# A 127-unit weight stream and its last stages: a new order of ring slots, of attention scores, of gelus and of the last down products

## The chip, the cores and the metric

The kernel runs on the 8 cores of one Trainium2 chip. Every core runs the same program on its own 32 columns of a 64-column grid and returns 8 of them; nothing passes between the cores. The metric is device time in microseconds of the slowest core. Engines are named as in the profile: PE is TensorE (matmuls), PEld its weight loads, DVE is VectorE, ACT ScalarE, POOL GpSimd, SP SyncE, which here only issues DMAs.

## The reference, cut to what matters

Two transformer blocks follow each other. All of the change lies in the last part of the second: neighbourhood attention, its output product, and a convolutional feed-forward.

```python
q = rms_norm_2(split_heads(h @ w_q), q_gain); k = rms_norm_2(split_heads(h @ w_k), k_gain); v = split_heads(h @ w_v)
kc = rms_norm_2(split_heads(hc @ w_k), k_gain); vc = split_heads(hc @ w_v)
x = x + g1 * (neighbourhood_attention(q, k, v, kc, vc, rpb) @ w_o)      # 16 heads of 64
...
def conv_ffn(h, w_up, conv_w, conv_b, w_down):                            # D = 1024, D_FF = 2816
    a, g = jnp.split(h @ w_up, 2, axis=-1)
    return (a * jax.nn.gelu(dwconv_centred(g, conv_w, conv_b), approximate=False)) @ w_down
x = x + g2 * conv_ffn(modulate(rms_norm_2(x, norm2), sh2, sc2), ...)
```

## The kernel before

**Weights.** All weights come as 127 units (`UNITS`), nearly all of them 128x2048 floats (1 MiB), which SP loads one after the other, in that order, with `load(n)`. SP takes its instructions strictly in order: `load(n)` first waits until the slot that unit n goes into is free, then issues one DMA, and only then comes to unit n+1. Up to `na_v` 3 (unit 89) the units go round three slots, `raw[0]` to `raw[2]`. Units marked as split are cut there by ACT into a high part (`whi`) and by DVE into a low part (`wlo`), in three buffer pairs. From unit 90 (`_from`) on no unit is split any more, other memory comes free, and the units go round a ring of 17 slots (`_ring`). Slots 3 to 8 lie on the `whi`/`wlo` pairs; 9 and 10 on the attention values `nv`, 11 on scratch of the head norms, 12 to 14 on the bias table `tab` and the queries, 15 on `h_hi`/`h_lo`, 16 on buffers of an earlier product with `w_mod` (`own_w`, read by DVE, loaded by POOL).

```python
_ring = [(_from + _j) % RAW_SLOTS for _j in range(RAW_SLOTS)] + LATE_RING
for _n in range(len(UNITS)):
    _s = _n % RAW_SLOTS if _n < _from else _ring[(_n - _from) % len(_ring)]
    SLOT_BEFORE.append(_last.get(_s))
```

`SLOT_BEFORE[n]` is the unit that had the slot before. If there is one, `load(n)` waits until PE is done with it (`pe_done`) or, for a split unit, until its low part is made (`w_lo`). For the first use of a late slot it waits for a fixed event: slots 3 to 8, 15 and 16 for the end of `na_v` 3 on PE, slots 9 to 14 for the first attention output product (`x_new`).

**The units at the end** are, in order: `na_v` 3, four `na_o` (attention output), two `nup` (first features of the feed-forward), twenty `wide` (five blocks of 512 features, four units each) and eleven `ndown`: 37 units after `na_v` 3.

**Attention.** After `na_scores(0)` PE makes `na_v(3)`, then the scores of heads 2 and 3. For each pair p of heads it then transposes the probabilities, makes the scores of pair p+2, and multiplies with the values (`na_values`). DVE adds the bias and takes the maximum (`na_max`, L1441), ACT takes the exponential (`na_exp`, L912), DVE divides (`na_norm`), PE transposes (L1952), ACT copies to SBUF (`na_probs`, L921), and ACT copies the result (`na_out`, L928). In the last two pairs `first_na_o` (L1978) starts the output product.

**Feed-forward.** For block b PE runs `own_tokens_part(b, range(4))`, `turn(b - 1)`, `own_tokens_part(b, range(4, 8))` (L2014; the second part uses the block's second and fourth unit), and `halo_tokens_part(b)` (L2022). `turn(b)` transposes the block's result, 4 tiles of 128 features, into four places in PSUM (L2036, L2037); before its third tile it waits until DVE has used the last tile of the block before (`fn_done`). ACT copies each tile's gate (`turned_gate`), DVE convolves (`conv`, L1500 to L1506, then `gated`, L1518, one feature tile later), ACT makes the gelu between them (L967). ACT also copies the next block's results out of PSUM (`ag_copy`, `halo_copy`) for the next turn.

**Down and end.** `ndown` i (L2058) multiplies two feature tiles with the 1024 output columns into one bank, 64 partitions for each half. Then ACT and DVE copy the sum to `yt`, PE transposes it, DVE adds gate and residual (L1536) and SP writes four pieces out.

Of the kernel before, what the change touches and what calls it, by code (L numbers as in the profile page):

```python
# [114 lines left out]
LATE_RING = [3, 4, 5, 6, 7, 8, 15, 16, 9, 10, 11, 12, 13, 14]  # L115
# [3 lines left out]
_ring = [(_from + _j) % RAW_SLOTS for _j in range(RAW_SLOTS)] + LATE_RING  # L119
# [34 lines left out]
OUT_ORDER = (0, 2, 1, 3)  # L154


def program(nc, t, out):
    ctx = ExitStack()
    with ctx:
# [201 lines left out]
        def landed(n):  # L361
# [39 lines left out]
        hf_done, nt_done, gs_done, gc_step, gl_done, fn_done, yt_done, yt_ps = (sem(n) for n in (  # L401
            "hf_done", "nt_done", "gs_done", "gc_step", "gl_done", "fn_done", "yt_done", "yt_ps"))
        y_done, y_out = sem("y_done"), sem("y_out")
# [31 lines left out]
        def na_score_bank(h):  # L435

            return (2 * slot("na_v", 3) if h // 2 % 2 else 4) + h % 2

        def na_turned_bank(h):

            return 2 * slot("na_o", 0) + 1 if h % 2 else 6
# [122 lines left out]
        def _(act):  # L564
# [366 lines left out]
            na_exp(0)  # L931
            na_exp(1)
            na_v(3)
            na_exp(2)
            na_exp(3)
# [80 lines left out]

            act.wait_ge(*done("ndown", FT // 2 - 1))
            act.activation(yt[0:64, :], ps[0:64, 0, :], ACT.Copy).then_inc(yt_done, 1)
# [3 lines left out]
        def _(dve):  # L1022
# [507 lines left out]
            dve.wait_ge(*done("ndown", FT // 2 - 1))  # L1530
            v_.tensor_copy(yt[64:P, :], ps[64:P, 0, :]).then_inc(yt_done, 1)
            for p in OUT_ORDER:
                dve.wait_ge(yt_ps, p % 2 + 1)
# [10 lines left out]
        def _(pe):  # L1544
# [359 lines left out]
            def na_v(i, to_sum=None):  # L1904
# [3 lines left out]
                token_unit("na_v", i, chunks, arrive=lambda k: head_sums(*to_sum) if k == 2 and to_sum else None)  # L1908
# [20 lines left out]
            def na_scores(p):  # L1929
# [4 lines left out]
                if p == 1:  # L1934

                    pe.wait_ge(nv_done, 4)
# [7 lines left out]
            def na_transpose(h):  # L1944
                pe.wait_ge(ns_norm, h + 1)
                if h == 1:

                    pe.wait_ge(nv_done, 3)
# [20 lines left out]
            na_v(3)  # L1969
            na_scores(1)  # L1970
# [11 lines left out]
            for p in range(NA_HEADS // 2):  # L1982
                na_transpose(2 * p)
                na_transpose(2 * p + 1)
                if 2 * p + 4 < NA_HEADS:
                    na_scores(p + 2)
                else:
# [61 lines left out]

            for i in range(FT // 2):  # L2050
# [3 lines left out]
                for k in (2 * i, 2 * i + 1):  # L2054
                    pe.wait_ge(fn_done, k + 1)
                    for half in range(2):
                        at = D * (k - 2 * i) + 512 * half
                        last = mm(ps[64 * half:64 * half + 64, 0, :], fn[:, k, :], w[:, at:at + 512],  # L2058
                                  start=k == 0, stop=k == FT - 1, skip_group_check=True)
                last.then_inc(pe_done, 1)  # L2060

            pe.wait_ge(yt_done, 2)
            for c in range(4):
                last = nc.tensor.transpose(ps[:, 4 + c // 2, P * c:P * c + P], yt[:, P * c:P * c + P], ident)
                if c % 2:
                    last.then_inc(yt_ps, 1)
# [126 lines left out]
```

## Time and profile before

| | us |
|---|---|
| median of 3 runs | 818.59 (817.42 to 875.53) |
| the profiled execution, its own time | 814.32 |
| its span, slowest core (core 0) | 812.5 |
| spans of the 8 cores | 803.9 to 812.5 (core 1: 807.2) |
| PE busy of that span | 778.8 (96%) |
| mean granted PE clock by core | 0.984 to 0.987 |

The span is what the trace covers; the execution's own time is 1.8 us longer. The profiled execution is some 4 us below the median of the runs; the sum is made against it and carried over to the median as a difference.

### The profile page before, as it was taken

To read this page: it belongs to the slowest core of one execution; us is meant where nothing else is said; L and a number is where in the kernel's file an instruction comes from. 1 tells how busy PE (TensorE), PEld (TensorE's weight loads), DVE (VectorE), ACT (ScalarE), POOL (GpSimd) and SP (SyncE) were. 2 spreads that over 40 slices of the span, in tenths; PEclk is the share of its full clock that TensorE was granted. 3 is DMA by queue.
4 is the path that set the end of the run, shared out by engine and by line. 5 is a ranking of instruction groups with operands and counts; after the bars stand their busy time and mean duration, and the time that the engine had idled before them with its cause. 6 is when DMAs were issued, how large, how long until landed. Compare 5 with 4: busy or idle time off the path is not lost.

```text
span 812.5 us, 13936 instructions; the slowest of 8 cores (803.9 to 812.5 us)
## 1 busy us (share of the span) xinstructions
PE 778.8 (96%) x5802; PEld 699.2 (86%) x5802; DVE 501.6 (62%) x785; ACT 374.2 (46%) x599; POOL 127.9 (16%) x116
## 2 busy tenths in 40 slices
PE   6999999999999999999999999999999898999887
PEld 5899999999999999999999999999989895853332
DVE  4745776454677474777877777888475427335351
ACT  4856444554864634445445444446243217342220
POOL 0000000000632000023545641114511100000000
PEclk8999999999999999999999999999999999999979
DMA  8843333334446774456877678865387728699950
GB/s 243 291 156 104 137 124 107 152 104 154 159 159 213 236 227 176 156 191 226 261 256 240 225 216 283 278 212 169 118 269 239 283 103 279 243 322 345 348 224 14
DMA packets 28671, 167.44 MB, mean 206 GB/s; under 512 B 3184, under 2 KB 3824, under 8 KB 12528
## 3 DMA queue, kind: packets, MB, share of 16 engines
q1 hardware_dynamic: 20160, 135.51, 49.4%
q10 hardware_dynamic: 4896, 16.62, 6.1%
q0 software_dynamic: 3552, 14.42, 5.7%
q8 instruction: 46, 0.75, 0.4%
q14 instruction: 17, 0.14, 0.1%
HBM read 166.28 MB, written 0.26 MB: 205 GB/s over the span
## 4 chain that ended last, share of the span: by engine, by line
PE 75%; DMA 12%; POOL 4%; DVE 4%; issue 3%; ACT 2%; ACTq 0%; DVEq 0%; POOLq 0%
PE ps L1549 18%; PE ps L1551 18%; PE ps L1550 18%; DMA own_w<-w_mod 6%; PE ps L2014 5%; PE ps L2058 3%; PE ps L1602 2%; DMA cb<-cb 2%; POOL tab L554 2%; PE ps L1723 2%; PE ps L1746 1%; DMA tab<-rpb 1%; PE ps L2022 1%; POOL hm_lo L525 1%; DVE own_junk L1415 1%
## 5 line engine op out<-in xcount | busy, mean ns | idle before, releaser
L1027 DVE TENSOR_TENSOR w_lo<-w_raw,w_hi 128x2048 fp32r<-128x2048 f32 (+3 forms) x90 | 197.7, 2197 | 96.0 <-ACT w_hi L579 88.1
L579 ACT ACTIVATE w_hi<-w_raw 128x2048 fp32r<-128x2048 f32 (+1 forms) x84 | 158.5, 1888 | 87.2 <-PE ps L1551 75.9
L1549 PE MATMUL ps<-xf_hi,w_hi 128*128 128x256 f32 x352 | 99.7, 283 | 0.4 <-DVE ft L1309 0.4
L1551 PE MATMUL ps<-xf_hi,w_lo 128*128 128x256 f32 x352 | 99.7, 283 | 0.0
L1550 PE MATMUL ps<-xf_lo,w_hi 128*128 128x256 f32 x352 | 98.7, 280 | 0.0
L1549 PE MATMUL ps<-xg_hi,w_hi 128*128 128x256 f32 (+1 forms) x256 | 74.2, 290 | 0.0
L1550 PE MATMUL ps<-xg_lo,w_hi 128*128 128x256 f32 (+1 forms) x256 | 73.8, 288 | 0.0
L1551 PE MATMUL ps<-xg_hi,w_lo 128*128 128x256 f32 (+1 forms) x256 | 73.6, 287 | 0.0
L1550 PEld LDWEIGHTS ps<-xf_lo,w_hi 128*128 128x128 f32 x352 | 67.0, 190 | 0.0
L1549 PEld LDWEIGHTS ps<-xf_hi,w_hi 128*128 128x128 f32 x352 | 66.1, 188 | 0.6 <-issue 0.6
L539 POOL TENSOR_TENSOR a_lo<-ff,a_hi 128x256 fp32r<-128x256 f32 x22 | 55.4, 2517 | 66.9 <-ACT a_hi L835 66.9
L1551 PEld LDWEIGHTS ps<-xf_hi,w_lo 128*128 128x128 f32 x352 | 65.9, 187 | 0.0
L1549 PE MATMUL ps<-a_hi,w_hi 128*128 128x256 f32 x176 | 49.9, 284 | 0.0
L1551 PE MATMUL ps<-a_hi,w_lo 128*128 128x256 f32 x176 | 49.8, 283 | 0.0
L1550 PE MATMUL ps<-a_lo,w_hi 128*128 128x256 f32 x176 | 49.4, 280 | 0.0
L1549 PEld LDWEIGHTS ps<-xg_hi,w_hi 128*128 128x128 f32 x256 | 48.3, 189 | 0.3
L1550 PEld LDWEIGHTS ps<-xg_lo,w_hi 128*128 128x128 f32 x256 | 48.3, 188 | 0.0
L1551 PEld LDWEIGHTS ps<-xg_hi,w_lo 128*128 128x128 f32 x256 | 48.2, 188 | 0.0
L1415 DVE CUSTOM_DVE_ANT_0 own_junk<-own_w,cb 128x1024 bf16<-128x1024 f32 x21 | 25.7, 1223 | 33.0 <-DMA own_w<-w_mod 32.9
L2014 PE MATMUL ps<-w_raw,hs_own 128*64 128x512 f32 x160 | 42.1, 678 | 0.0
L1223 DVE CUSTOM_DVE_ANT_0 mod_junk<-wm,cb 128x1024 bf16<-128x1024 f32 x32 | 40.5, 1266 | 0.4
L832 ACT ACTIVATE fs<-ft 128x256 f32<-128x256 f32 x22 | 9.2, 419 | 60.2 <-DVE ft L1309 60.2
(354 smaller groups left out, 2078.5 us busy)
## 6 DMA issues: line engine op xcount, KB each, us to landing
w_raw<-w SPq DMA_DIRECT2D x121, 1024.0 KB, 6.7
wm<-w_mod ACTq DMA_DIRECT2D x27, 512.0 KB, 5.3
own_w<-w_mod POOLq DMA_DIRECT2D x21, 512.0 KB, 5.9
w_raw<-w SPq DMA_DIRECT2D x4, 768.0 KB, 5.8
xall<-xall ACTq DMA_DIRECT2D x5, 256.0 KB, 10.0
tab<-rpb POOLq DMA_DIRECT2D x1, 1280.0 KB, 10.6
cst<-cst SPq DMA_DIRECT2D x1, 1188.0 KB, 17.5
x<-x SPq DMA_DIRECT2D x1, 1088.0 KB, 22.4
```

The costliest lines, as they stand in the source:

```text
L539: pool.tensor_tensor(a_lo[:, i, :], ff[:, i % 2, :], a_hi[:, i, :].bitcast(F32), ALU.subtract).then_inc(a_l, 1)
L554: pool.tensor_tensor(tab[:, h, :], cst[0:T2, C_WIN:C_WIN + T1], tab[:, h, :], ALU.subtract).then_inc(tab_done, 1)
L579: act.activation(whi[j % SPLIT_SLOTS][:, 0:cols], raw[SLOT[n]][:, 0:cols], ACT.Copy).then_inc(w_hi, 1)
L1027: return v_.tensor_tensor(to, full, high.bitcast(F32), ALU.subtract)
L1223: v_.tensor_tensor_reduce(out=(mod_junk if j < MOD_FIRST else down_junk)[:, :], in0=wm[:, b % 2, :], in1=cb[vector][:, :], scale=1.0, scal ...
L1415: v_.tensor_tensor_reduce(out=own_junk[:, :], in0=own_w[m % OWN_RING][:, :], in1=cb[0][:, :], scale=1.0, scalar=0.0, op0=ALU.mult, op1=ALU ...
L1549: mm(o, w_h, x_h, start=first, stop=False, **kw)
L1550: mm(o, w_h, x_l, start=False, stop=False, **kw)
L1551: return mm(o, w_l, x_h, start=False, stop=last, **kw)
L1602: last = mm(o[:, m, :], w[:, 256 * k + P * m:256 * k + P * m + P], x[:, k, :], start=k == 0 and m == 0, stop=k == KT - 1, skip_group_check ...
L2014: last = mm(ps[64 * part:64 * part + 64, ag_bank(b), :], hs_own[:, k, :], wide_weights(b, part, k), start=k == 0, stop=k == KT - 1, skip_g ...
L2058: last = mm(ps[64 * half:64 * half + 64, 0, :], fn[:, k, :], w[:, at:at + 512], start=k == 0, stop=k == FT - 1, skip_group_check=True)
```

## The change

It has four parts.

- **Ring slots.** The ring after `na_v` 3 is written out anew, and each late slot gets a wait of its own.
- **Scores.** The scores of heads 2 and 3 are issued inside `na_v(3)`, after three of its eight k steps, into banks that are free then. In the loop over pairs, pair 0 has the scores of pair 2 between its two transposes. ACT runs the first four exponentials before it copies `na_v` 3, and `na_probs` before `na_out`.
- **Gelus and gated product.** ACT runs a block's four gelus in a row and only then copies the next block's results. DVE runs the last gated product of a block ahead of the first convolution of the next.
- **Last down units.** `ndown` works in column pieces of 256 in two banks; the last three units run in two passes, all of the first columns, then all of the second, and `yt` is copied by halves.

```diff
-LATE_RING = [3, 4, 5, 6, 7, 8, 15, 16, 9, 10, 11, 12, 13, 14]
+V_RAW = [INDEX["na_v", i] % RAW_SLOTS for i in range(1, 4)]
+V_PAIR = [[3 + 2 * (ORDINAL[INDEX["na_v", i]] % SPLIT_SLOTS) + h for h in range(2)] for i in range(1, 4)]
+LATE_RING = [V_RAW[0], V_RAW[1], *V_PAIR[0], V_RAW[2], *V_PAIR[1], 16, *V_PAIR[2], 15, 11, 12, 13, 14, 9, 10]
-_ring = [(_from + _j) % RAW_SLOTS for _j in range(RAW_SLOTS)] + LATE_RING
+_ring = LATE_RING
...
-                if before is None and WIDE_SLOTS <= s < LATE_SLOTS:
-                    sp.wait_ge(x_new, X_BEFORE["na_o"] + 1)
-                elif before is None and s >= RAW_SLOTS:
-                    sp.wait_ge(*done("na_v", 3))
-                    if s == ALL_SLOTS - 1:
+                if before is None and s >= RAW_SLOTS:
+                    for v in range(1, 4):
+                        if s in V_PAIR[v - 1]:
+                            sp.wait_ge(*done("na_v", v))
+                    if s == 16:
                         sp.wait_ge(own_done, OWN_BLOCKS)
+                        sp.wait_ge(xr_done, KT)
...
                 elif before is not None and before in ORDINAL:
                     sp.wait_ge(w_lo, ORDINAL[before] + 1)
                 elif before is not None:
                     sp.wait_ge(pe_done, before + 1)
...
             for p in range(NA_HEADS // 2):
+                na_probs(2 * p)
+                na_probs(2 * p + 1)
                 if p:
                     na_out(p - 1)
-                na_probs(2 * p)
-                na_probs(2 * p + 1)
...
-                gelu(i)
-                gelu(i + 1)
+                for c in range(4):
+                    gelu(i + c)
                 if b + 1 < BLOCKS:
                     ag_copy(b + 1)
-                gelu(i + 2)
-                if b + 1 < BLOCKS:
                     halo_copy(b + 1)
-                gelu(i + 3)
...
+                last_of_block = i > OLD_TILES and (i - OLD_TILES) % 4 == 0
+                if last_of_block:
+                    gated(i - 1)
                 conv(i)
-                gated(i - 1)
+                if not last_of_block:
+                    gated(i - 1)
...
             na_scores(0)
-            na_v(3)
-            na_scores(1)
+            na_v(3, scores=lambda: na_scores(1))
...
+            def down_pieces(k, w, col):
+                for half in range(2):
+                    at = D * (k % 2) + 512 * half + 256 * col
+                    last_down[0] = mm(ps[64 * half:64 * half + 64, 2 * col, 0:256], fn[:, k, :], w[:, at:at + 256],
+                                      start=k == 0, stop=k == FT - 1, skip_group_check=True)
             for i in range(FT // 2):
                 n = INDEX["ndown", i]
                 pe.wait_ge(*landed(n))
...
+            for col in range(2):
+                for k in range(2 * LAST_UNITS, FT):
+                    down_pieces(k, raw[SLOT[INDEX["ndown", k // 2]]], col)
+                last_down[0].then_inc(down_done, 1)
```

`LAST_UNITS` is 8, so that units 8, 9 and 10 are the last three. The waits of the other late slots are 15: end of `na_v` 3; 11: head norms and `nv` done; 12 and 13: 7 and 16 maxima taken; 14: 16 scores made; 9 and 10: all values used.

**SP, the loads from `na_v` 3 on.** In these rows the number of `w_raw` is the slot plus 49 (49 is slot 0, 51 slot 2). Before, `na_v` 3, `na_o` 0 to 3, `nup` 0 and 1, then `wide`:

```order
L480 DMA w_raw_51<-w 128x2048 [waits w_lo]
L480 DMA w_raw_49<-w 128x2048 [waits pe_done]
L480 DMA w_raw_50<-w 128x2048 [waits w_lo]
L480 DMA w_raw_51<-w 128x2048 [waits w_lo]
L480 DMA w_raw_52<-w 128x2048 [waits pe_done]
L480 DMA w_raw_53<-w 128x2048 [waits pe_done]
L480 DMA w_raw_54<-w 128x2048 [waits pe_done]
L480 DMA w_raw_55<-w 128x2048 [waits pe_done]
```

The first row is `na_v` 3; the `pe_done` of the second is that of `na_q` 3, those from the fifth row on that of `na_v` 3. Of the kernel after, the same units:

```order
L501 DMA w_raw_51<-w 128x2048 [waits w_lo] x2
L501 DMA w_raw_50<-w 128x2048 [waits w_lo]
L501 DMA w_raw_56<-w 128x2048 [waits pe_done]
L501 DMA w_raw_57<-w 128x2048 [waits pe_done]
L501 DMA w_raw_51<-w 128x2048 [waits pe_done]
L501 DMA w_raw_52<-w 128x2048 [waits pe_done]
L501 DMA w_raw_53<-w 128x2048 [waits pe_done]
L501 DMA w_raw_54<-w 128x2048 [waits pe_done]
```

The first row now holds `na_v` 3 and `na_o` 0 in the same slot 2, and the fifth, `nup` 0, goes into slot 2 again: both `V_RAW[0]` and `V_RAW[2]` are 2 (units 86 and 89 modulo 3), and slot 0 isn't in the ring. The `pe_done` of that fifth row is the end of `na_o` 0; every later load stands behind it.

**PE, the end of `na_v` 3.** L1942 are the scores, L1952 the transposes, L1964 the values. Before:

```order
L1551 MATMUL ps<-w_hi_67,hc_lo 128x256
L1942 MATMUL ps<-nkT,nqT 80x512 [waits nv_done]
L1942 MATMUL ps<-nkT,nqT 80x512
L1952 MATMUL ps<-cst,sc 128x80 [waits ns_norm]
L1952 MATMUL ps<-cst,sc 128x80 x3
L1952 MATMUL ps<-cst,sc 128x80 [waits nv_done,ns_norm]
L1952 MATMUL ps<-cst,sc 128x80 x3
L1942 MATMUL ps<-nkT,nqT 80x512 [waits ns_exp]
```

After (L1575, L1983 and L1973 are the old L1551, L1952 and L1942):

```order
L1575 MATMUL ps<-w_hi_67,hc_lo 128x256
L1983 MATMUL ps<-cst,sc 128x80 [waits ns_norm]
L1983 MATMUL ps<-cst,sc 128x80 x3
L1973 MATMUL ps<-nkT,nqT 80x512 [waits ns_exp]
L1973 MATMUL ps<-nkT,nqT 80x512
L1983 MATMUL ps<-cst,sc 128x80 [waits nv_done,ns_norm]
L1983 MATMUL ps<-cst,sc 128x80 x3
```

The scores of heads 2 and 3, which waited for the copy of `na_v` 3, have gone up into `na_v` 3; those of heads 4 and 5 stand between the first two transposes.

**DVE, where one block of 512 features ends and the next begins.** Before:

```order
L1506 TENSOR_TENSOR gc<-gc,gt 128x64 [waits gc_step]
L1518 TENSOR_TENSOR fn<-ps,gl 128x64 [waits turned,gl_done]
L1500 TENSOR_SCALAR gc<-gs,vec 128x64 [waits gl_done,gs_done]
L1503 SCALAR_TENSOR_TENSOR gt<-gs,vec,cst 128x64 [waits gc_step]
L1506 TENSOR_TENSOR gc<-gc,gt 128x64 [waits gc_step]
```

After:

```order
L1523 TENSOR_TENSOR gc<-gc,gt 128x64 [waits gc_step]
L1535 TENSOR_TENSOR fn<-ps,gl 128x64 [waits turned,gl_done] x2
L1517 TENSOR_SCALAR gc<-gs,vec 128x64 [waits gl_done,gs_done]
L1520 SCALAR_TENSOR_TENSOR gt<-gs,vec,cst 128x64 [waits gc_step]
L1523 TENSOR_TENSOR gc<-gc,gt 128x64 [waits gc_step]
```

Two gated products now stand together at the block's end, and the first convolution of the next block, which needs the next turn (`gs_done`), comes behind both.

## Rows read from the trace of the kernel before

**Rows 1.** Waits from 640 us on: us in total, times, longest.
```profile
PE ps L2036 <- DVE fn L1518: 7.9, 4, 2.0
...
SPq L480 <- DVE xr L1465: 26.4, 2, 26.0
SPq L480 <- PE ps L1551: 17.1, 1, 17.1
```

**Rows 2.** Timeline of PE, blocks: start, duration, line, count, [idle before].
```profile
744.87 0.33 PE L2036 MATMUL ps<-cst,turn_ag 128*128 128x128 f32 x1 [1.98 <-DVE fn L1518]
...
745.54 5.35 PE L2014 MATMUL ps<-w_raw,hs_own 128*64 128x512 f32 x16
750.83 1.92 PE L2022 MATMUL ps<-w_raw,hs_halo 128*32 128x512 f32 x16
752.68 3.65 PE L2014 MATMUL ps<-w_raw,hs_own 128*64 128x512 f32 x16
...
759.93 5.01 PE L2014 MATMUL ps<-w_raw,hs_own 128*64 128x512 f32 x16
...
774.21 6.39 PE L2014 MATMUL ps<-w_raw,hs_own 128*64 128x512 f32 x16
...
786.59 20.78 PE L2058 MATMUL ps<-w_raw,fn 128*64 128x512 f32 x88
```

**Rows 3.** Stretches: length, busy by engine, PE clock, DMA share, GB/s.
```profile
744.80:750.80 6.00, 5.93 (x22) 2.08 (x22) 3.92 (x18) 0.96 (x6) 0.00 (x0) 0.72 0.99 340
750.80:756.80 6.00, 6.00 (x40) 2.02 (x38) 0.22 (x1) 1.66 (x4) 0.00 (x0) 1.00 0.98 345
```

**Rows 4.** Timelines of DVE and PE ahead of `na_v` 3; `own_w` landings, issued at 641.47 and 606.15.
```profile
647.23 1.23 DVE L1415 CUSTOM_DVE_ANT_0 own_junk<-own_w,cb 128x1024 bf16<-128x1024 f32 x1 [1.44 <-DMA own_w<-w_mod]
...
649.12 0.54 PE L1894 MATMUL ps<-q_sq,cst 128*128 128x160 f32 x2 [1.30 <-ACT q_sq L873]
...
own_w<-w_mod POOLq DMA_DIRECT2D x1, 512.0 KB, 5.6
...
own_w<-w_mod POOLq DMA_DIRECT2D x1, 512.0 KB, 4.1
```

**Rows 5.** Timelines of ACT and PE, attention.
```profile
673.71 0.68 ACT L912 ACTIVATE sc<-ps,small 80x512 f32<-80x512 f32 x1 [1.96 <-DVE small L1441]
...
692.39 0.68 ACT L912 ACTIVATE sc<-ps,small 80x512 f32<-80x512 f32 x1 [0.44 <-DVE small L1441]
...
694.21 0.77 ACT L921 ACTIVATE pn<-ps 128x320 f32<-128x320 f32 x2
...
701.23 1.95 PE L1602 MATMUL ps<-no,w_raw 128*128 128x80 f32 x16
```

**Rows 6.** SP's loads, 643 to 655 and 655 to 700 us; landing of those issued at 702.03 and 764.99.
```profile
643.94 9.62 SPq L480 DMA_DIRECT2D w_raw<-w  x3
...
670.72 5.31 SPq L480 DMA_DIRECT2D w_raw<-w  x8
...
w_raw<-w SPq DMA_DIRECT2D x26, 1024.0 KB, 24.7
...
w_raw<-w SPq DMA_DIRECT2D x1, 1024.0 KB, 6.5
...
w_raw<-w SPq DMA_DIRECT2D x1, 1024.0 KB, 19.8
```

**Rows 7.** Bytes moved, 720 to 773 us (core 0, core 1), 776 to 779 (core 0).
```profile
DMA packets 2505, 18.24 MB, mean 344 GB/s; under 512 B 282, under 2 KB 282, under 8 KB 282
...
DMA packets 2484, 18.11 MB, mean 342 GB/s; under 512 B 275, under 2 KB 275, under 8 KB 275
...
DMA packets 170, 1.25 MB, mean 418 GB/s; under 512 B 17, under 2 KB 17, under 8 KB 17
```

**Rows 8.** Timeline of DVE, end.
```profile
807.43 0.69 DVE L1531 COPY yt<-ps 64x512 f32<-64x512 f32 x1 [16.34 <-PE ps L2058]
808.65 1.62 DVE L1536 SCALAR_TENSOR_TENSOR y<-ps,small,xr 128x64 f32<-128x64 f32 x8 [0.53 <-PE ps L2064]
```

More of the change, by code:

```diff
@@ L154 @@
 OUT_ORDER = (0, 2, 1, 3)
+LAST_UNITS = FT // 2 - 3
 def program(nc, t, out):
@@ L435, in na_score_bank @@
         def na_score_bank(h):
-            return (2 * slot("na_v", 3) if h // 2 % 2 else 4) + h % 2
+            return (2 * slot("na_o", 0) if h // 2 == 1 else 2 * slot("na_v", 3) if h // 2 % 2 else 4) + h % 2
         def na_turned_bank(h):
-            return 2 * slot("na_o", 0) + 1 if h % 2 else 6
+            return 2 * slot("na_v", 3) + 1 if h == 1 else 2 * slot("na_o", 0) + 1 if h % 2 else 6
         def ag_bank(b):
@@ L465, in load @@
                 before, s, cols = SLOT_BEFORE[n], SLOT[n], unit_cols(name, i)
-                if before is None and WIDE_SLOTS <= s < LATE_SLOTS:
-                    sp.wait_ge(x_new, X_BEFORE["na_o"] + 1)
-                elif before is None and s >= RAW_SLOTS:
-                    sp.wait_ge(*done("na_v", 3))
-                    if s == ALL_SLOTS - 1:
-                        sp.wait_ge(own_done, OWN_BLOCKS)
+                if before is None and s >= RAW_SLOTS:
[3 more added lines that the diff above has]
+                    if s == 16:
+                        sp.wait_ge(own_done, OWN_BLOCKS)
+                        sp.wait_ge(xr_done, KT)
+                    elif s == 15:
+                        sp.wait_ge(*done("na_v", 3))
+                    elif s == 11:
+                        sp.wait_ge(hn_done, 8)
+                        sp.wait_ge(nv_done, 4)
+                    elif s in (12, 13):
+                        sp.wait_ge(ns_max, 7 if s == 12 else NA_HEADS)
+                    elif s == 14:
+                        sp.wait_ge(ns_ps, NA_HEADS)
+                    elif s in (9, 10):
+                        sp.wait_ge(no_ps, NA_HEADS // 2)
                 elif before is not None and before in ORDINAL:
@@ L929, in na_out @@
                 last.then_inc(no_sb, 1)
-            na_exp(0)
-            na_exp(1)
+            for h in range(4):
+                na_exp(h)
             na_v(3)
-            na_exp(2)
-            na_exp(3)
             for p in range(NA_HEADS // 2):
+                na_probs(2 * p)
+                na_probs(2 * p + 1)
                 if p:
                     na_out(p - 1)
-                na_probs(2 * p)
-                na_probs(2 * p + 1)
                 if 2 * p + 4 < NA_HEADS:
@@ L1007, in _ @@
                     turned_gate(b, c)
-                gelu(i)
-                gelu(i + 1)
+                for c in range(4):
+                    gelu(i + c)
                 if b + 1 < BLOCKS:
                     ag_copy(b + 1)
-                gelu(i + 2)
-                if b + 1 < BLOCKS:
                     halo_copy(b + 1)
-                gelu(i + 3)
-            act.wait_ge(*done("ndown", FT // 2 - 1))
-            act.activation(yt[0:64, :], ps[0:64, 0, :], ACT.Copy).then_inc(yt_done, 1)
+            for col in range(2):
+                act.wait_ge(down_done, col + 1)
+                act.activation(yt[0:64, 256 * col:256 * col + 256], ps[0:64, 2 * col, 0:256], ACT.Copy).then_inc(yt_act, 1)
         @block.vector
@@ L1903, in _, with na_v @@
                     stats("e2", bank(7, T1), acc_e2[:, :], wait=(n_acc["e2"], ACC_AT["e2"] + KT + 1))
-            def na_v(i, to_sum=None):
+            def na_v(i, to_sum=None, scores=None):
                 sources = ((h_hi, h_lo, 0), (h_hi, h_lo, P), (hc_hi, hc_lo, 0), (hc_hi, hc_lo, P))
@@ L1907, in na_v, with arrive @@
                            token_tiles("na_v", i)[:, c, :]) for c, (x, y, at) in enumerate(sources)]
-                token_unit("na_v", i, chunks, arrive=lambda k: head_sums(*to_sum) if k == 2 and to_sum else None)
+                def arrive(k):
+                    if k == 2 and to_sum:
+                        head_sums(*to_sum)
+                    if k == 3 and scores:
+                        scores()
+                token_unit("na_v", i, chunks, arrive=arrive)
             to_sum = None
@@ L1934, in na_scores @@
                 if p == 1:
-                    pe.wait_ge(nv_done, 4)
+                    pe.wait_ge(nv_done, 3)
                 if p >= 2:
@@ L1983, in _ @@
                 na_transpose(2 * p)
+                if p == 0:
+                    na_scores(2)
                 na_transpose(2 * p + 1)
-                if 2 * p + 4 < NA_HEADS:
+                if p and 2 * p + 4 < NA_HEADS:
                     na_scores(p + 2)
-                else:
+                elif p:
                     first_na_o(range(4) if p == NA_HEADS // 2 - 2 else range(4, 6))
@@ L2055, in _ @@
                     pe.wait_ge(fn_done, k + 1)
[L2056 to L2062, printed above, removed]
+                    if i < LAST_UNITS:
+                        for col in range(2):
+                            down_pieces(k, w, col)
+                if i < LAST_UNITS:
+                    last_down[0].then_inc(pe_done, 1)
+            for col in range(2):
+                for k in range(2 * LAST_UNITS, FT):
+                    down_pieces(k, raw[SLOT[INDEX["ndown", k // 2]]], col)
+                last_down[0].then_inc(down_done, 1)
             for c in range(4):
+                if c % 2 == 0:
+                    pe.wait_ge(yt_act, c // 2 + 1)
+                    pe.wait_ge(yt_dve, c // 2 + 1)
                 last = nc.tensor.transpose(ps[:, 4 + c // 2, P * c:P * c + P], yt[:, P * c:P * c + P], ident)
```

15 lines of the change are left out of this document (9 added, 6 removed).

## The prediction

> **What bounds the kernel now.** I read the spans first: core 0 is the slowest with 812.5 us (the table above), and PE is busy for 96% of it, so time goes where PE waits, where its clock falls, or behind its last product. All four edits lie after 640 us, so the waits from there come next. Two kinds matter. PE waits four times, 7.9 us in all, ahead of the third tile of a turn, for a gated product of DVE [rows 1]. And SP, which is never counted as busy, waits 17.1 us for the end of `na_v` 3 and 26.4 us for the first output product [rows 1]: the loads run in two bursts, 8 units from 670.72 and 26 from 702.03 [rows 6]. In the timeline of PE the reader should see what a turn's wait costs beyond itself: after 1.98 us of waiting the next own-token part takes 5.35 us, where the same 16 rows take 3.65 a little later [rows 2]; the granted clock is 0.72 in that stretch and 1.00 in the next [rows 3], so for a time PE ran at the lower of its two levels, 1.2 GHz. No PE wait in this stretch is put down to a weight: the last unit was issued at 764.99, landed 19.8 us later, at 784.8 [rows 6], and the down products ran from 786.59 to 807.4 [rows 2]. The weights had some 20 us to spare. That spare time is what the change spends.
>
> **The ring.** I take the edits in the order of the program, but this one decides, so it comes first. The order of SP's instructions shows slot 2 twice in the new ring: `na_o` 0 goes there, and `nup` 0, four units later, again. `load(nup 0)` therefore waits until PE has finished `na_o` 0, and SP takes nothing out of turn: behind that one wait stand `nup` 0 and 1, all 20 `wide` and all 11 `ndown`, 33 units, whatever their own slots allow. Before, 8 units were issued from 670.72 on [rows 6], which at 3.05 us each (below) had landed by about 697, ahead of the 26 of 702.03. In the new kernel only the four `na_o` units go ahead (about 653.5 us, when the low part of `na_v` 3 is made, for which the third of the three loads from 643.94 waits before the change [rows 6]), and 33 units are left at the end of `na_o` 0. That is 7 units more at about the same point of the program.
>
> What a unit takes: from the first landing of the long burst, 702.03 + 6.5 = 708.5, to the last at 784.8 there are 25 further units in 76.3 us, 3.05 us each [rows 6]. The middle of it ran at 344 GB/s on core 0 and 342 on core 1 [rows 7], again 1.05 MB / 344 = 3.05. At the end, with fewer cores loading, core 0 had 418 GB/s, 2.5 us a unit [rows 7].
>
> The Trainium skill, HBM Reference (section Specifications), says that the two cores of a pair share about 716 GB/s and that one alone measures about 425. By 358 for each, a unit would be 2.93 us, and the last landing below would come 3.8 us earlier; the rows are 4% under that for the pair, and close to it for one alone.
>
> **The start of the burst, T0.** Two edits move the end of `na_o` 0, which was at about 701.4, since the next product starts at 701.23 [rows 5].
> - `na_o` 0's load no longer starts at 643.94 but at about 653 [rows 6], since it now waits for the low part of `na_v` 3. It shared the DMA engines with two `own_w` loads: one of these took 5.6 us, and 4.1 at a quiet time; DVE waited 1.44 us for it and PE 1.30 us behind DVE [rows 4]. I take 1.2 us off (0 to 1.3).
> - Attention: the exponentials of heads 2 and 14 start at 673.71 and 692.39, six pairs apart, 3.11 us a pair [rows 5]. In the new order the pair of heads 2 and 3 runs under `na_v` 3, and the pair 4 and 5 takes its place: a scores step moves into `na_v` 3 and PE is as late by that, the copy of `na_v` 3 and the scores after it then stand where those before did, so heads 4 and 5 start their exponentials at about 673.8. One pair less is 3.0 us. A pair is then a ring of exponential, norm, maximum, without ACT's `na_out` in it, some 0.1 us shorter, 0.5 in five. Against that, `na_out` 5 now stands behind two `na_probs`, 0.77 us [rows 5], and the first output product waits for it. Together 2.6 us (2 to 3.3).
>
> So T0 is 701.4 - 1.2 - 2.6 = 697.6 (696.8 to 699.5).
>
> **The stream against PE.** Unit j of the burst lands at 697.6 + 6.5 + 3.05 j. PE, 3.8 us earlier than before, meets block 0's second half at 719.3 as j = 5 lands (719.4). From there PE needs two halves of 3.65, a halo part of 1.92 and a turn of about 1.0, 10.2 us a block [rows 2], and four units take 12.2. PE now waits for weights 0.6 to 1.6 us at each half. So the four waits of 1.98 that the gelu and DVE edits take away, and most of the slow clock behind them (1.70, 1.36 and 2.74 us in three blocks [rows 2], about 0.7 in the down products: 20.78 against 88 rows of 3.65 / 16 = 0.228), come back as waits for weights. Where these edits hold PE up they are covered by the same stream: all four gelus now stand ahead of the copies that the next turn needs, which shows only at the last turn, with no own-token part ahead of it; there it costs about 1 us, and `ndown` waits for weights anyway.
>
> The last of the eleven `ndown` units is j = 32: 697.6 + 6.5 + 97.6 = **801.7 us**, 17 us later than before. PE without a limit from weights would want it at 786 (worked out with the first rival), so the landing sets the end.
>
> **The end.** The loop waits for all eleven units before it starts the two passes, so the products of the last three, which could have begun as units 8 and 9 landed, all follow the last landing: 24 of the 88 rows, 24 x 0.228 = 5.5 us at full clock. PE has idled some 4 us by then, twice the wait after which the rows show the lower clock, so I add 1.6 us, the size of that loss [rows 2] (0 to 3.5). Behind the last product: before, 807.4 to 812.5, 5.1 us, of it 0.69 for `yt`, 1.62 for the eight results [rows 8]. The halved copy gains nothing here: the first two transposes still follow both passes on PE, and DVE's second copy stands behind the first four results (0.3 + 0.8 + 0.4 + 0.4 + 0.8 = 2.7 to the last result, against 2.8).
>
> **The sum.** 801.7 + 5.5 + 1.6 + 5.1 = 813.9 us of span against 812.5: +1.4, or 815.7 against the execution's own 814.32. On the median of 818.59 that is **820.0**. Its bounds: T0 0.8 earlier or 1.9 later; a unit at 3.00 or 3.15 us (-1.6, +3.2); clock -1.6 or +1.9. Added in part, 814 to 827.
>
> **Rivals.**
> - *The weights keep pace* (faster). If a unit took 2.5 us throughout, as it does for core 0 when others have finished [rows 7], the last would land at 784.1 and PE would bound: 3.8 + 7.9 [rows 1] + 5.8 + 0.7 gained, and about 2.5 given back at the last turn, where PE waits for the copies behind the gelus and its clock falls. 812.5 - 15.7 = 796.8, median 802.9; the last three units would be wanted at 796.8 - 5.1 - 5.5 = 786. Against it: both cores at 344 and 342 for 53 us, and nothing in the change lessens what they load. 5%.
> - *The queue runs dry* (slower). `wide` 15 is the third user of slot 2, after `wide` 11, and waits for the whole of block 2, halo part included. By the sum that ends at 743.8 + 3.65 + 1.92 = 749.3, and an issue into an empty queue lands 6.5 us later [rows 6], 755.8, when the stream itself would bring it, 755.9. From 749.4 on, each microsecond of PE's delay is one for everything behind. The price: waits of 1.3 to 1.5 us in blocks 1 and 2 may bring the lower clock, 1.4 to 2.7 us each [rows 2], partly taken up by the next wait. For it: those waits are near the 1.98 that brought it. Against it: a slow part shortens the wait after it. 2 to 8 us more: 822 to 828. 20%.
> - *The change takes a little* (faster within 2%): passes at full clock and a unit at 3.0: 816 to 812. 10%.
>
> **How the numbers follow.** The forecast has 65%, the rivals 5, 20 and 10. The range 812 to 828 leaves out the first rival and the far ends, less than 2 in 10. A difference of 2%, 16 us, is about what a measurement of this kernel can tell from no change; the gain reaches it only with the first rival at its best, and the loss only if the queue runs dry for over 10 us: 0.04 faster, 0.92 within, 0.04 slower.
>
> **What would show it.** SP issues 4 units near 653 us, none until about 697.6, then many; the last lands near 802. PE waits for a DMA ahead of own-token parts and `ndown` rows; the waits for DVE in the turns are gone. The scores of heads 2 and 3 lie inside `na_v` 3. The down products spread over some 30 us and end near 808 to 809. I am wrong if PE's last product ends before 800, if units land faster than 2.9 us apart, or if SP doesn't stop between 654 and 695.

## The result, and the profile after

The changed kernel takes 825.41 us (median; 822.06 to 901.5), the kernel before 816.48 in the same runs: a ratio of 1.0106, 95% interval 1.0085 to 1.0127. By that ratio it is 8.7 us slower. I had forecast a change of +1.4 us, with +8.7 inside the range but not as the likeliest case. The profiled execution took 822.06 us and was the fastest of its eight; its slowest core is core 3 with a span of 820.3, against 813.9 in my sum and 812.5 before. All rows of the changed kernel are of core 3 unless another core is named. Both medians contain a few executions in which one die ran at a lower clock; the ratios here and below leave them out.

The waits of SP in the changed kernel come first (us in total, times, longest):

```profile
SPq L501 <- PE ps L2008: 42.9, 1, 42.9
...
SPq L501 <- PE ps L2054: 29.7, 2, 28.2
SPq L501 <- DVE w_lo L1044: 22.8, 1, 22.8
```

L2008 is `first_na_o`, the old L1978. SP stops for 42.9 us until `na_o` 0 is done: this is the second use of slot 2. Then 28.2 us in one piece for a halo part (L2054), the third use. In the kernel before, the long stops were 17.1 and 26.0 us [rows 1], with 8 units issued between them. The timeline of SP from 660 us on shows what was left behind the first stop (start, duration, count):

```profile
698.88 78.00 SPq L501 DMA_DIRECT2D w_raw<-w  x33
```

and the DMA view shows the time from issue to landing for the first of these, the 18th and the last (issued at 698.9, 754.1 and 774.1):

```profile
w_raw<-w SPq DMA_DIRECT2D x1, 1024.0 KB, 6.8
...
w_raw<-w SPq DMA_DIRECT2D x1, 1024.0 KB, 7.1
...
w_raw<-w SPq DMA_DIRECT2D x1, 1024.0 KB, 33.7
```

So 33 units stand behind the end of `na_o` 0, where there were 26 [rows 6]; the first lands at 705.7, the last at 807.8. PE's waits and its timeline (start, duration, count, [idle before]) give the other side:

```profile
PE ps L2088 <- DMA w_raw<-w: 11.2, 6, 5.8
PE ps L2046 <- DMA w_raw<-w: 9.1, 7, 2.3
PE ps L2046 <- issue: 2.9, 1, 2.9
PE ps L2008 <- ACT no L949: 1.7, 2, 1.6
PE ps L2111 <- DVE yt L1556: 1.5, 1, 1.5
```

```profile
723.44 3.65 PE L2046 MATMUL ps<-w_raw,hs_own 128*64 128x512 f32 x16 [2.91 <-issue]
...
748.53 3.65 PE L2046 MATMUL ps<-w_raw,hs_own 128*64 128x512 f32 x16 [1.34 <-DMA w_raw<-w]
752.11 1.92 PE L2054 MATMUL ps<-w_raw,hs_halo 128*32 128x512 f32 x16
...
761.34 3.65 PE L2046 MATMUL ps<-w_raw,hs_own 128*64 128x512 f32 x16 [2.28 <-DMA w_raw<-w]
...
781.78 5.40 PE L2088 MATMUL ps<-w_raw,fn 128*64 128x256 f32 x48
...
800.39 1.95 PE L2088 MATMUL ps<-w_raw,fn 128*64 128x256 f32 x16 [1.53 <-DMA w_raw<-w]
808.11 6.90 PE L2088 MATMUL ps<-w_raw,fn 128*64 128x256 f32 x48 [5.77 <-DMA w_raw<-w]
```

The four waits for the gated product [rows 1] are gone, and on this core every own-token part takes 3.65 us (5.01 to 6.39 behind the waits in [rows 2]). In their place stand 20.3 us of waits for weights and one of 2.9 us ("issue") that ends at 723.4, as the sixth of the 33 units lands. The last landing at 807.8 sets the end: 6.90 us for the two passes, then 5.3 to the end of the span.

On other cores of the same execution some parts behind such waits ran at the lower clock (a mean granted clock of 0.67 on core 0 from 736 to 741 us, and of 0.72 on core 7 from 724 to 730). Own-token parts of core 0, and then of core 7:

```profile
722.79 3.65 PE L2046 MATMUL ps<-w_raw,hs_own 128*64 128x512 f32 x16 [2.40 <-issue]
...
735.57 5.35 PE L2046 MATMUL ps<-w_raw,hs_own 128*64 128x512 f32 x16 [1.75 <-DMA w_raw<-w]
```

```profile
724.62 5.35 PE L2046 MATMUL ps<-w_raw,hs_own 128*64 128x512 f32 x16 [2.41 <-issue]
```

Last, the rate of the stream: moved bytes of core 3 from 698 to 820 us, in 40 slices of 3.05 us:

```profile
GB/s 0 301 317 266 298 309 309 338 344 333 347 347 344 352 344 347 363 336 306 250 328 309 344 338 341 347 325 344 336 336 355 336 328 406 411 54 0 0 15 71
```

The reader should see three things: six slow slices at the start (266 to 317), a dip to 250 in the slice from 756, and 406 to 411 near the end, when core 2, the other core of the pair, has its last unit (it starts its own last pass at 800.74, counted from its own start).

### The profile page after: what moved, and what is told of

The parts are those of the page before. It is cut to its first block, busy times and chain, and to the rows that moved or that the text cites. A ratio compares the mean times of both kernels' runs of the same rounds, so it can differ in the third digit from the quotient of the medians.

```text
span 820.3 us, 14118 instructions; the slowest of 8 cores (810.1 to 820.3 us)
## 1 busy us (share of the span) xinstructions
PE 773.8 (94%) x5890; PEld 705.1 (86%) x5890; DVE 499.1 (61%) x786; ACT 375.1 (46%) x600; POOL 127.5 (16%) x116
## 4 chain that ended last, share of the span: by engine, by line
PE 67%; DMA 21%; POOL 4%; DVE 3%; issue 3%; ACT 2%; SPq 0%; ACTq 0%; DVEq 0%; POOLq 0%
PE ps L1573 18%; PE ps L1575 18%; PE ps L1574 18%; DMA w_raw<-w 10%; DMA own_w<-w_mod 6%; DMA cb<-cb 2%; PE ps L1626 2%; POOL tab L575 2%; PE ps L1747 1%; DMA tab<-rpb 1%; PE ps L1770 1%; DVE own_junk L1432 1%; PE ps L1995 1%; DMA vec<-vec 1%; POOL hm_lo L546 1%
## 5 line engine op out<-in xcount | busy, mean ns | idle before, releaser
L1575 PE MATMUL ps<-xf_hi,w_lo 128*128 128x256 f32 x352 | 99.6, 283 | 0.0
L1575 PE MATMUL ps<-xg_hi,w_lo 128*128 128x256 f32 (+1 forms) x256 | 73.5, 287 | 0.0
L1575 PEld LDWEIGHTS ps<-xf_hi,w_lo 128*128 128x128 f32 x352 | 65.8, 187 | 0.0
L1575 PE MATMUL ps<-a_hi,w_lo 128*128 128x256 f32 x176 | 49.8, 283 | 0.0
L1575 PEld LDWEIGHTS ps<-xg_hi,w_lo 128*128 128x128 f32 x256 | 48.2, 188 | 0.0
L2046 PE MATMUL ps<-w_raw,hs_own 128*64 128x512 f32 x160 | 36.5, 597 | 12.1 <-DMA w_raw<-w 9.1
L2046 PEld LDWEIGHTS ps<-w_raw,hs_own 128*64 128x64 f32 x160 | 12.4, 136 | 32.4 <-issue 31.5
```

The source lines that it names most:

```text
L1575: return mm(o, w_l, x_h, start=False, stop=last, **kw)
L2046: last = mm(ps[64 * part:64 * part + 64, ag_bank(b), :], hs_own[:, k, :], wide_weights(b, part, k), start=k == 0, stop=k == KT - 1, skip_g ...
```

## The experiments

All ratios are against the kernel before, run on the same chip in the same series. Four kernels take the change apart, four more measure single terms, and the last four follow what these showed. Rows are of the slowest core of a run's profiled execution unless another core is named.

**1. The slot that stands twice.** The whole change, but the ring begins with slot 0 in place of the doubled 2.

```diff
-LATE_RING = [V_RAW[0], V_RAW[1], *V_PAIR[0], V_RAW[2], *V_PAIR[1], 16, *V_PAIR[2], 15, 11, 12, 13, 14, 9, 10]
+LATE_RING = [INDEX["na_q", 3] % RAW_SLOTS, V_RAW[1], *V_PAIR[0], V_RAW[2], *V_PAIR[1], 16, *V_PAIR[2], 15, 11, 12, 13, 14, 9, 10]
```

> All of the change, but the first entry of the new ring is slot 0 (freed by na_q 3) and no longer slot 2, so that no slot stands twice. Theory A (the stream): the loss comes from nup 0's load waiting for the end of na_o 0, which leaves 33 weight units to land after it; with the entry mended the units go ahead as their slots come free, PE bounds again, and the time is 12 to 17 us under the kernel before (ratio about 0.982). Theory B (the orders): the new orders on ACT, DVE and PE or the two passes cost time themselves; then this kernel stays within 4 us of the changed one, ratio 1.00 to 1.01. The price at the start: na_o 0's load comes early again beside the own_w loads, up to 1.2 us.

Measured: 800.37 us, ratio 0.9824 (0.98 to 0.9847), span 796.4. PE's waits and SP's timeline from 655 to 690 us:

```profile
PE ps L1573 <- DVE w_lo L1044: 1.9, 1, 1.9
PE ps L2008 <- ACT no L949: 1.7, 2, 1.6
PE ps L2111 <- DVE yt L1556: 1.5, 1, 1.5
PE ps L2068 <- ACT turn_ag L1008: 1.5, 1, 1.5
```

```profile
656.14 33.66 SPq L501 DMA_DIRECT2D w_raw<-w  x11
```

Eleven units go out while the attention runs, where the changed kernel issued none after its four, and PE no longer waits for a weight to land. One number in the ring is worth 0.028, some 23 us. The span is close to the 796.8 of my first rival, "the weights keep pace", but by another way and partly by luck: the units did not land faster, they were issued earlier, and on this core (4) the attention gave 0.5 us where that sum had 2.6.

**2. The ring alone**, with the new waits of the loads, on the kernel before.

> The kernel before with the new ring and its waits alone; attention, gelus, gated products and down products as before. Theory A: na_o 0 ends about 700, 33 units of 3.1 to 3.2 us follow, the last lands near 808 to 810, one unit of down products and the end come behind it: 815 to 818 us of span on the slowest core, 3 to 6 us over the kernel before (ratio 1.004 to 1.008). Theory B: the ring costs nothing, ratio 0.998 to 1.002.

Measured: 821.15 us, ratio 1.0072 (1.0054 to 1.009). PE's waits, and its down products:

```profile
PE ps L2055 <- DVE fn L1537: 7.9, 4, 2.0
PE ps L2033 <- DMA w_raw<-w: 2.7, 4, 1.2
```

```profile
793.49 20.71 PE L2077 MATMUL ps<-w_raw,fn 128*64 128x512 f32 x88
```

Here the old waits for the gated product stay, waits for weights add to them in the first blocks, and by the time of the down products PE is so late that all 88 rows run without a gap. The ring loses time by itself: 0.0072 of the 0.0106 of the whole change.

**3. Everything but the ring**: scores, gelus, gated product and two passes, with the old ring.

> All of the change but the ring: slots and waits of the loads as before. Theory A: attention 2.6 us, the four waits in the turns 7.9 us, the slow clock behind them 6.5 us, less 2.5 us at the last turn: some 14 us under the kernel before (ratio 0.983), and no wait of PE for a weight. Theory B: ratio 1.00 to 1.01, as the changed kernel.

Measured: 799.72 us, ratio 0.9801 (0.978 to 0.9822). No wait for weights. So the change is a gain of about 16 us that its ring turns into a loss of 8.7.

**4. Gelus and gated product alone.**

> The kernel before with the gelus in a row and the last gated product ahead of the next block's first convolution, nothing else. Theory A: the four waits of 1.98 us in the turns go (7.9 us) and with them the lower clock behind them (6 to 7 us), 1.5 to 2.5 us are given back at the last turn, where the copies stand behind four gelus: 11 to 12 us under the kernel before, ratio 0.985 to 0.987. Theory B: ratio 0.998 or above, as the waits move to other places.

Measured: 800.13 us, ratio 0.9828 (0.9811 to 0.9845), a little more than expected. Its down products:

```profile
771.23 20.71 PE L2060 MATMUL ps<-w_raw,fn 128*64 128x512 f32 x88
```

These two orders carry nearly all of the gain; runs 10 and 11 part them.

**5. One pass.** The changed kernel with the last three down units in one pass, each as it lands:

```diff
-                    if i < LAST_UNITS:
-                        for col in range(2):
-                            down_pieces(k, w, col)
...
-            for col in range(2):
-                for k in range(2 * LAST_UNITS, FT):
-                    down_pieces(k, raw[SLOT[INDEX["ndown", k // 2]]], col)
-                last_down[0].then_inc(down_done, 1)
+                    for half in range(2):
+                        at = D * (k - 2 * i) + 512 * half
+                        last = mm(ps[64 * half:64 * half + 64, 0, :], fn[:, k, :], w[:, at:at + 512],
+                                  start=k == 0, stop=k == FT - 1, skip_group_check=True)
+                last.then_inc(pe_done, 1)
```

> The changed kernel with the down product of the last three units in one pass again, each unit as it lands, as in the kernel before; ring, scores and gelus as changed. Theory A (the end is set by the landing of the last unit, and the two passes put three units' work of 6.9 us behind it where one unit's 1.95 us would do): 4 to 5 us under the changed kernel's 825.4, so 820.5 to 821.5, ratio to the kernel before about 1.005; behind the last landing one part of 1.95 us. Theory B (the two passes shorten the tail and were no part of the loss): no gain against the changed kernel, ratio 1.010 or above.

Measured: 816.2 us, ratio 1.002 (1.0004 to 1.0036), beyond theory A's 4 to 5 us under the changed kernel. Its end on PE (core 4, the slowest):

```profile
805.60 1.94 PE L2085 MATMUL ps<-w_raw,fn 128*64 128x512 f32 x8 [0.55 <-DMA w_raw<-w]
808.04 1.94 PE L2085 MATMUL ps<-w_raw,fn 128*64 128x512 f32 x8 [0.51 <-DMA w_raw<-w]
810.78 0.66 PE L2091 MATMUL ps<-cst,yt 128*128 128x128 f32 x4 [0.80 <-DVE yt L1550]
```

The last unit starts at 808.04, as in the changed kernel (808.11), and the span ends 7.1 us later instead of 12.2. That is 5.1 us between these two executions. The ratios give 1.0106 - 1.002 = 0.0086, 7 us, with an uncertainty of some 2 us from the two intervals, so that nothing beyond the 5.1 is shown. Set beside run 2 (1.0072), this run also shows that the other parts of the change keep some 4 us of their gain under the new ring, with a like uncertainty, and that the two passes cost about as much or more.

**6. The doubled slot three places later**, so that eight units go ahead of the wait:

```diff
-LATE_RING = [V_RAW[0], V_RAW[1], *V_PAIR[0], V_RAW[2], *V_PAIR[1], 16, *V_PAIR[2], 15, 11, 12, 13, 14, 9, 10]
+LATE_RING = [V_RAW[0], V_RAW[1], *V_PAIR[0], *V_PAIR[1], 16, V_RAW[2], *V_PAIR[2], 15, 11, 12, 13, 14, 9, 10]
```

> The changed kernel with the second entry of slot 2 three places later in the ring, so that four loads (the first two gated units and two of the down product) go out ahead of the one that waits for the end of the first output unit, and 29 instead of 33 stand behind it. Theory A (what is lost is the number of loads behind that wait, at 3.15 us each): 4 x 3.15 = 12.6 us less in the chain of loads, so that the last landing comes near 795, against the 807.9 of the changed kernel; the time about 813 (down product then partly bound by TensorE), ratio about 0.995. Theory B (an early landing is no use as long as one slot stands twice, since the doubled entry drains the queue later instead): the same as the changed kernel, 1.0106.

Measured: 810.08 us, ratio 0.9951 (0.9933 to 0.9968). SP's timeline, up to and from 690 us, and PE's last products:

```profile
652.86 19.04 SPq L501 DMA_DIRECT2D w_raw<-w  x8
...
703.47 69.13 SPq L501 DMA_DIRECT2D w_raw<-w  x29
```

```profile
797.29 7.64 PE L2088 MATMUL ps<-w_raw,fn 128*64 128x256 f32 x48 [5.81 <-DMA w_raw<-w]
```

The slot still stands twice, but with four units fewer behind it the last pass starts 10.8 us earlier. Counted from the first issue behind the wait (703.47 here, 698.88 in the changed kernel) it is 93.8 us against 109.2, 15.4 less, where I expected 12.6 for four units; the first issue itself came 4.6 us later, because on this core (7) the attention took 45.5 us (the table under run 9 has 40.9 for core 3 of the changed kernel). The count of loads behind the wait is most of what costs, as the sum had it; the loads that were left also came a little faster, 3.12 us each in place of 3.19.

**7. The scores alone**, and **9. the scores with the sixth pair's result copied first** (the edit of run 9 against run 7):

```diff
             for p in range(NA_HEADS // 2):
+                if p == NA_HEADS // 2 - 2:
+                    na_out(p - 1)
                 na_probs(2 * p)
                 na_probs(2 * p + 1)
-                if p:
+                if p and p != NA_HEADS // 2 - 2:
                     na_out(p - 1)
```

> The kernel before with the attention's part of the change alone: the second pair's scores inside the last value unit, the third pair's between the first two transposes, their PSUM banks, and ScalarE's order for them. Prediction's size: 2.6 us less in the attention's waits, all of which stays on the path, since TensorE sets the end of the kernel before: 812, ratio 0.997. Rival: the waits are only moved to later pairs, where ScalarE's exponentials set the period: 1.000.

> The run with the attention's part alone, and one thing more: at the seventh pair of heads ScalarE copies the sixth pair's result ahead of the two copies of the transposed probabilities, as in the kernel before. In the run with the attention's part alone TensorE waits 1.57 us there, and on about half of the cores what follows runs at a lower clock for about 4 us, which costs them 1.7 us. Theory (the lower clock follows from that wait): the wait is about 0.8 us, no core falls to the lower clock there, from the first scores to the last matmul of the first output unit 40.2 us on every core (43.1 before), ratio 0.9965. Rival (the lower clock comes anyway, or the wait only moves to the next pair): some cores still take 42 us or more, ratio 0.999 as before.

Measured: 815.46 us, ratio 0.9992 (0.9974 to 1.001) for run 7; 811.89, 0.9967 (0.9954 to 0.9979) for run 9. The prediction's 2.6 us did not show in run 7 (0.0008, or 0.7 us, inside the interval). PE of run 7, on core 0 and then on core 3, from the wait for `na_out` on, with the stretch's granted clock on core 3 behind them (length, busy by engine, PE clock, DMA share, GB/s):

```profile
692.07 1.98 PE L1982 MATMUL ps<-no,w_raw 128*128 128x80 f32 x16 [1.57 <-ACT no L928]
693.89 1.29 PE L1969 MATMUL ps<-pn,nv 128*128 128x160 f32 x8
```

```profile
690.17 1.99 PE L1982 MATMUL ps<-no,w_raw 128*128 128x80 f32 x16 [1.57 <-ACT no L928]
691.99 2.39 PE L1969 MATMUL ps<-pn,nv 128*128 128x160 f32 x8
```

```profile
692.00:696.00 4.00, 4.00 (x24) 3.96 (x24) 0.00 (x0) 0.95 (x3) 0.00 (x0) 0.57 0.95 401
```

The wait is the same, and behind it core 3 runs most of four microseconds at the lower level, 1.2 GHz (a granted clock of 0.57 as the mean of the stretch), while core 0 does not. The time from the first scores to the start of the second output unit, by core, in the profiled executions:

| | us, cores 0 to 7 |
|---|---|
| before | 43.1 43.1 43.1 43.2 43.1 43.1 43.1 43.2 |
| run 7, scores alone | 40.9 44.2 40.9 42.6 40.9 40.9 42.6 42.6 |
| changed kernel | 41.0 42.6 42.6 40.9 40.9 42.6 42.6 42.6 |
| run 9, result first | 40.3 40.3 40.3 40.3 40.3 40.3 40.3 40.3 |

In run 9 the wait is 0.93 us on all eight cores and none falls to the lower level; of its slowest core:

```profile
691.83 1.98 PE L1984 MATMUL ps<-no,w_raw 128*128 128x80 f32 x16 [0.93 <-ACT no L928]
```

The theory named 40.2 us and 0.9965; its rival, that the lower clock comes anyway, is out.

**8. Two passes alone.**

> The kernel before with the last three units of the down product in two passes of 256 columns alone, and the copies of the result split over the two. With all weights there ahead of time, the price is 6 x 2 more matmuls of half the columns at the same columns in sum, and a tail with two semaphores: prediction's size, a tail 0.2 us longer: 1.000, within 0.002. Rival: the first half's copies and transposes overlap the second pass and the end is 1 us earlier: 0.9985 or below.

Measured: 814.82 us, ratio 1.0002 (0.9989 to 1.0016). Where weights are ahead, the two passes neither cost nor give.

**10. The gated product first, alone** (VectorE), and **11. the four gelus first, alone** (ScalarE); the edit of run 10:

```diff
+                last_of_block = i > OLD_TILES and (i - OLD_TILES) % 4 == 0
+                if last_of_block:
+                    gated(i - 1)
                 conv(i)
-                gated(i - 1)
+                if not last_of_block:
+                    gated(i - 1)
```

> The kernel before with VectorE's part of the gelu change alone: the gated product ahead of the next convolution at each last tile of a block; ScalarE's order as before. Theory A (the 2.0 us wait of TensorE ahead of the halo parts is for that gated product's order on VectorE; shorter gaps also keep the clock up): the wait falls to about 0.5 us or to nothing, and with it most of the 14 us that both parts together gave, ratio 0.984 to 0.990. Theory B (the late gelu on ScalarE is what the product waits for): the wait stays near 2 us, ratio 0.998 to 1.000.

> The kernel before with ScalarE's part of the gelu change alone: the four gelus of a block ahead of the copies for the next block's turn; VectorE's order as before. Theory A (VectorE's order is what TensorE waits for): the gelus are earlier by one copy of 0.5 us or so, the wait of 2.0 us goes down by no more than that, ratio 0.995 to 1.000. Theory B (the late gelu is what the product waits for): the wait falls by half or more and the clock stays up, ratio 0.984 to 0.990.

Measured: 797.93 us, ratio 0.9801 (0.9787 to 0.9816) for run 10; 814.89, 1.0007 (0.9995 to 1.0019) for run 11. The down products on PE, of run 10 and of run 11, and what PE waits for in run 11:

```profile
771.76 19.10 PE L2063 MATMUL ps<-w_raw,fn 128*64 128x512 f32 x88
```

```profile
785.08 21.70 PE L2055 MATMUL ps<-w_raw,fn 128*64 128x512 f32 x88
```

```profile
PE ps L2033 <- DVE fn L1515: 7.9, 4, 2.0
```

VectorE's order is all of the gain, and more than expected: the waits vanish, not shrink, and so does every slow stretch behind them. The 88 down rows take 19.10 us in one go, 0.217 each, on all eight cores, where 20.78 stood before [rows 2]. ScalarE's order gives nothing. With both parts (run 4) PE waits 1.5 us for the copies ahead of the last turn and on four of the eight cores the 88 rows take 20.7 to 20.8, so together they are about 2 us worse than VectorE's part alone (0.9828 against 0.9801).

**12. What the runs point to**: the old ring, with the first output unit's load held until the own features are through; scores as in run 9; VectorE's order alone; two passes, with the first half's transposes inside the second.

```diff
+                    if (name, i) == ("na_o", 0):
+                        sp.wait_ge(own_done, OWN_BLOCKS)
...
                 for k in range(2 * LAST_UNITS, FT):
+                    if col and k == 2 * LAST_UNITS + 3:
+                        turn_down(0)
                     down_pieces(k, raw[SLOT[INDEX["ndown", k // 2]]], col)
```

> What the runs point to: the ring of the kernel before (no slot twice), with the first output unit's load held until the own features' products are through; the attention's part of the change with the sixth pair's result copied first; VectorE's gated product first, ScalarE's order as before; the last three units in two passes with the first half's two transposes inside the second pass. From the run of the change without its ring (799.7, 0.9801): 1.2 us from the own features, 1.7 to 2.4 from the attention (the wait and the lower clock behind it), 1.0 from the tail, in sum 3.9 to 4.6: 795 to 796, ratio 0.975 to 0.976. Rival (these gaps are covered by others): 0.980.

Measured: 795.68 us, ratio 0.9768 (0.9755 to 0.9781), the fastest of all, a little short of the 0.975 to 0.976 expected and clear of the rival's 0.980. Two of its parts add up to all of it: run 10 times run 9 is 0.9801 x 0.9967 = 0.9769. What the held load and the transposes give beyond that is not shown, and neither was run alone. Its end on PE shows the transposes under the second pass, and a last wait of 0.62 us, 1.50 in the changed kernel:

```profile
786.68 0.44 PE L2096 MATMUL ps<-cst,yt 128*128 128x128 f32 x2
787.04 1.52 PE L2077 MATMUL ps<-w_raw,fn 128*64 128x256 f32 x12
789.18 0.41 PE L2096 MATMUL ps<-cst,yt 128*128 128x128 f32 x2 [0.62 <-DVE yt L1545]
```

## Why the prediction was right in its mechanism and wrong in its size

- **Slot 2 twice, 33 units behind the end of `na_o` 0**: right. SP issues 33 from 698.88 on, and runs 1 and 6 show that this entry, and the number of loads behind it, decide.
- **The gains are covered by the stream**: right in the main. They are worth 14 to 16 us without the ring (runs 3, 4 and 10). With it some 4 us are left (run 5 against run 2), and the two passes take these back; the waits for the gated product became waits for weights.
- **T0 = 697.6**: measured 698.9, so 1.3 late. The attention gave 2.2 us (43.1 on core 0 before, 40.9 on core 3 now), where I had 2.6, and 0.5 on the five cores on which the new wait of 1.57 us brought the lower clock. I had put the cost of that wait at one `na_probs`, 0.77 us; it grew from 0.42 to 1.57, by 1.15, and the clock behind it was not in the sum. The first scores start at 657.8 on core 3 against 658.1 on core 0 before, so that from `own_w` only 0.4 of my 1.2 is seen between these two; single cores scatter by more than that (657.0 to 660.1 before, on the later core of each pair).
- **First landing, 6.5 us**: measured 6.8.
- **A unit takes 3.05 us**: this is the step that failed. From 705.7 to 807.8 the 32 further units took 102.0 us, 3.19 each, 4.4 us more than the 97.6 of the sum, and above my upper bound of 3.15. Run 2 has the same 32 units in 101.1 us, 3.16 each. I had read 3.05 as a mean over the old burst and confirmed it in its middle, from 720 us on [rows 7]. The rows that I left out are those at both ends. Core 0 of the kernel before, by stretch:

```profile
710.00:720.00 10.00, 10.00 (x89) 9.63 (x90) 3.05 (x16) 4.42 (x15) 0.00 (x0) 1.00 0.99 305
...
770.00:780.00 10.00, 8.02 (x28) 3.51 (x28) 5.31 (x23) 1.45 (x10) 0.00 (x0) 0.66 0.99 378
```

The old burst, too, ran at 305 GB/s at first and made up for it when core 1 had finished. By landings, old and new:

| stretch | before, core 0 | changed, core 3 |
|---|---|---|
| first seven units after the first | 3.33 us each | 3.48 |
| middle | 14 units, 3.07 | 21 units, 3.13 |
| the unit issued into the dry queue | none | 4.6 |
| last, the other core finished | 4 units, 2.49 | 3 units, 2.47 |

With the old burst's own pieces, 7 x 3.33 + 22 x 3.07 + 3 x 2.49, the 32 units would have taken 98.3 us, so that the two ends explain 0.7 of the 4.4. The rest is new in this run: a start 1.0 slower, 1.6 for the dry queue and 1.2 in the middle. Why the start and the middle were slower no run here separates; in run 2 the first seven took 3.29 each, so that the slower start does not come every time.

- **The queue runs dry**: the second rival came true in part. `wide` 15 was issued at 754.1, just after block 2's halo part ended at 754.03 (I had 749.3), and landed at 761.2, 4.6 us after the unit before it. That is the one unit above: some 1.6 us. Its price in the lower clock did not come on core 3: behind waits of 1.34 and 2.28 us the own-token parts kept 3.65 us. On cores 0 and 7 it came (5.35 us, shown above), but their last units landed earlier (805.6 and 806.6), and their spans, 819.8 and 819.1, are a little shorter. So 825.4 lies in that rival's range, 822 to 828, for a small part of its reason; that much is luck.
- **The end**: right. The two passes took 6.9 us (5.5 + 1.6 in the sum). The same 48 pieces took 5.40 at 781.78, so 1.5 us went to the lower clock behind the wait of 5.77 us (a granted clock of 0.50 from 808 to 810 us, 1.00 from 812 on); on core 0 they took 8.46. They began 0.3 us after the last landing, and the rest took 5.3 (5.1).
- **Smaller slips.** The loss in the 88 down rows before was 1.7 us and not 0.7, as they take 19.10 at full clock (run 10) and not 20.1. The terms of the attention add up to 2.7, not 2.6, and the lower bounds of the sum to 816, not 814. The eight units of the first old burst had landed at 699.3, not 697. None of these moves the landing of the last unit by more than 0.1 us.

In sum 1.3 for T0, 0.3 for the first landing, 4.4 for the stream, 0.3 ahead of the passes, -0.2 in them and 0.2 behind them are 6.3 us above the forecast's span of 813.9; the trace has 820.3.

The Trainium skill, HBM Reference (section Specifications), has about 716 GB/s for two cores of a pair, 358 each, and some 425 for one alone. This trace has 266 to 317 in the first six slices, 325 to 363 in most of those after them and 406 to 411 near the end, alone. An estimate from that page's 358 makes a unit 2.93 us, further off than the 3.05 that I took; the measured 3.19 decides.

## What to carry to other kernels

Where one engine issues all loads in order, count what stands behind each wait and multiply by the time of one load: a slot that comes up twice in a ring costs nothing by itself, but everything queued behind it. Take that time of one load from stretches like those to come, with the start after a stop and the neighbour's load in it, and give it a margin: the mean of one burst, 3.05 us, stood against 3.16 and 3.19 in two bursts of the new ring, in part because a later wait emptied the queue once more. And part a change before judging it: one moved line on VectorE was worth 2% here, and the new ring hid it.

## What was not expected of the hardware

The lower clock does not follow from the length of one wait. On PE, 1.98 us brought it in the kernel before [rows 2, 3]; 1.57 us brought it on four of eight cores in run 7 and on five in the changed kernel; 0.93 us on none of eight in run 9. Yet in the changed kernel waits of 2.91 and 2.28 us on core 3 and of 2.40 on core 0 were followed by parts at full clock, while 2.41 us on core 7 and 1.75 on core 0 were followed by parts of 5.35 us. What decides between them no run here separates, and it stays open. What it costs is plain: 1.6 us on three cores of run 7 and 3.3 on one, and 1.6 us over the 88 down rows of run 4 (20.71 on its slowest core) against those of run 10.
